# A reserved strip at the top of on-chip memory made 128 bytes smaller, under the weight rings

### Which function is being tuned?

```python
def mixer_a(hn, w_in, w_out, q_gain, k_gain, t5_bias):
    proj = hn @ w_in
...
    y = y.reshape(b, s, BRANCH_WIDTH).astype(hn.dtype) * jax.nn.silu(gate)
    return y @ w_out

def first_block(x, norm_gain, a_w_in, a_w_out, ...):
    for i in range(DEPTH):
        hn = rms_norm(x, norm_gain[i])
...
            y = mixer_a(hn, a_w_in[j], a_w_out[j], a_q_gain[j], a_k_gain[j], t5_bias)
...
            y = mixer_b(hn, b_w_in[j], b_w_out[j], b_q_gain[j], b_k_gain[j], b_rpb[j])
        x = x + y.astype(x.dtype)
    return x
```

### What was edited?

LINE is 16, so that a line is 16 floats, or 64 bytes. The strip edge had 8 + 32 = 40 floats in each partition, 160 bytes, and now has 8 floats, 32 bytes. The tiles that are allocated from the right end after it (w_high, w_low, later merge_w_high and merge_w_low) lie 128 bytes higher.

```diff
@@ -2739,7 +2739,7 @@
         T.X0, T.Y = sb("X0", [P, KT, SEQ]), sb("Y", [P, KT, SEQ])
 
         T.HH, T.HL = (ctx.enter_context(nc.sbuf_tensor(n, [P, KT, SEQ], F32R)) for n in ("h_high", "h_low"))
-        ctx.enter_context(nc.sbuf_tensor("edge", [P, LINE // 2 + 2 * LINE], F32, side="right"))
+        ctx.enter_context(nc.sbuf_tensor("edge", [P, LINE // 2], F32, side="right"))
         rings = ctx.enter_context(ExitStack())
         ring = lambda name, slots: rings.enter_context(nc.sbuf_tensor(name, [P, slots, KT, P], F32R, side="right"))
         T.wh, T.wl = ring("w_high", RING), ring("w_low", RING)
```

### Where does the old version spend its time?

The page is one execution under the profiler, slowest core; times in us unless marked ns, Lnnn a source line. Parts: engine busy times, 40 slices in busy tenths (PEclk is TensorE's granted clock), DMA queues, the critical chain, the costliest instruction groups (busy, mean ns, idle before and its releaser), DMA issues. The chain is left out here.

```text
span 1698.1 us, 30316 instructions
## 1 busy us (share of the span) xinstructions
PE 1578.5 (93%) x12050; PEld 1288.7 (76%) x12050; DVE 813.7 (48%) x1662; ACT 766.4 (45%) x1407; POOL 784.5 (46%) x472
## 2 busy tenths in 40 slices
PE   7899999999999998889999988999978898899997
PEld 4788888888888886667777766676757886688876
DVE  4224342433434345345655434279536764575535
ACT  4535536363544534346556643245664343232222
POOL 4734425262534433364455543425647651365651
PEclk8999999999999999999999998999988999799999
DMA  7413232231323230354544203432000000333331
GB/s 172 120 56 97 74 92 87 66 113 53 112 69 98 64 89 1 94 140 138 152 126 141 79 28 87 117 77 75 26 27 3 3 4 15 87 99 97 89 89 60
DMA packets 247188, 136.60 MB, mean 80 GB/s; under 512 B 24390, under 2 KB 241518, under 8 KB 246999
## 3 DMA queue, kind: packets, MB, share of 16 engines
q1 hardware_dynamic: 220824, 109.19, 23.5%
q10 hardware_dynamic: 26224, 25.47, 5.3%
HBM read 132.11 MB, written 2.52 MB: 79 GB/s over the span
## 5 line engine op out<-in xcount | busy, mean ns | idle before, releaser
L318 PE MATMUL a_proj<-h_low,w_high 128*128 128x512 f32 x472 | 190.1, 403 | 1.5 <-POOL h_low L931 0.8
L912 POOL TENSOR_TENSOR a_sq_low<-a_sq,a_sq_high 128x512 fp32r<-128x512 f32 x48 | 62.0, 1291 | 279.1 <-ACT a_sq_high L764 279.1
L892 POOL TENSOR_TENSOR w_low<-a_w_raw,w_high 128x1024 fp32r<-128x1024 f32 x64 | 158.3, 2474 | 66.3 <-ACT w_high L731 66.3
L320 PE MATMUL a_proj<-h_high,w_high 128*128 128x512 f32 x472 | 185.7, 393 | 0.0
L319 PE MATMUL a_proj<-h_high,w_low 128*128 128x512 f32 x472 | 184.6, 391 | 0.0
L892 POOL TENSOR_TENSOR w_low<-b_w_raw,w_high 128x1024 fp32r<-128x1024 f32 x40 | 103.3, 2584 | 101.0 <-ACT w_high L731 101.0
L318 PE MATMUL b_proj<-h_low,w_high 128*128 128x512 f32 x288 | 116.4, 404 | 1.4 <-POOL h_low L931 0.8
L320 PE MATMUL b_proj<-h_high,w_high 128*128 128x512 f32 x288 | 113.3, 394 | 0.0
L319 PE MATMUL b_proj<-h_high,w_low 128*128 128x512 f32 x288 | 112.8, 392 | 0.0
L812 ACT ACTIVATE a_pt<-a_turned 128x512 f32<-128x512 f32 x64 | 37.8, 591 | 154.2 <-PE a_turned L610 154.2
L318 PEld LDWEIGHTS a_proj<-h_low,w_high 128*128 128x128 f32 x472 | 88.8, 188 | 23.1 <-DVE a_qk L962 3.2
(11 more groups left out here) (451 smaller groups left out, 4306.0 us busy)
## 6 DMA issues: line engine op xcount, KB each, us to landing
a_w_raw<-in_a_w_in_dram SPq DMA_DIRECT2D x78, 512.0 KB, 3.7
b_w_raw<-in_b_w_in_dram SPq DMA_DIRECT2D x30, 512.0 KB, 4.2
b_ada_w<-in_ada_w_dram ACTq DMA_DIRECT2D x24, 512.0 KB, 3.6
f_wt<-in_w_in_dram SPq DMA_DIRECT2D x22, 512.0 KB, 3.8
a_bias<-scr_a ACTq DMA_DIRECT2D x16, 576.0 KB, 4.7
sparse_w_raw<-in_w_in_dram SPq DMA_DIRECT2D x17, 512.0 KB, 3.8
a_w_raw<-in_a_w_out_dram SPq DMA_DIRECT2D x8, 512.0 KB, 3.7
b_w_raw<-in_b_w_out_dram SPq DMA_DIRECT2D x8, 512.0 KB, 3.9
```

Of the source, the lines that this page charges most:

```text
L318: nc.tensor.matmul(out, lh, rl, start=first, stop=False)
L320: return nc.tensor.matmul(out, lh, rh, start=False, stop=last)
L892: nc.gpsimd.tensor_tensor(low(slot_of(b)), raw[:, n % RAW, :, :], high(slot_of(b)), ALU.subtract).then_inc(s_wl, 1)
L912: nc.gpsimd.tensor_tensor(sql[:, :], sq[:, u % 2, :], sqh[:, :], ALU.subtract).then_inc(s_sql, 1)
```

### How fast was the old version?

| | before |
|---|---|
| time, median of 3 runs | 1699.86 us (1694.35 to 1704.79) |
| time of the profiled execution | 1699.86 us |
| span of the profiled execution | 1698.1 us |
| TensorE busy (matmuls) | 1578.5 us, 93% |
| TensorE busy (weight loads) | 1288.7 us, 76% |
| VectorE busy | 813.7 us, 48% |
| ScalarE busy | 766.4 us, 45% |
| GpSimd busy | 784.5 us, 46% |
| mean granted TensorE clock | 0.969 of full speed |

### Did it help?

Slower: a run takes 0.72% more time than it did.

| | before | after |
|---|---|---|
| time, median | 1700.32 us (1694.35 to 1704.79, 6 runs) | 1711.86 us (1710.18 to 1713.44, 6 runs) |
| profiled execution: time, span | 1699.86, 1698.1 us | 1709.94, 1708.1 us |
| TensorE busy (matmuls) | 1578.5 us | 1589.8 us |
| TensorE busy (weight loads) | 1288.7 us | 1289.2 us |
| mean granted TensorE clock | 0.969 | 0.969 |

The change makes the kernel slower by 11.5 us: the ratio is 1.0072 with a 95% interval of 1.0058 to 1.0085. The two programs hold the same instructions in the same order on every engine.

The account below looks back on a forecast made before the run. The prediction took TensorE to set the end, busy 435 of 440 us in layer a. With no instruction, transfer or wait changed, it added nothing: 1699.9 + 0 = 1700 us, range 1689 to 1710.

Parts of the forecast that it names:

- No term to add: Whole kernel: only instructions touching a ring could change duration, and none was expected to; 1699.9 + 0 = 1700 us.
- the slots lie at many places: Ring loads (188 ns) and matmuls (388 to 394 ns): nearly one value across three slots and eight blocks per slot.
- comparison of the merge ring with a tile on the other side of memory: Merge stage: GpSimd's subtraction takes 2402 ns into ring, 2408 into tile; matmuls 399 from ring, 392 from tile.
- A load stays hidden behind the matmul ahead: TensorE weight loads: each ends well within the matmul ahead, so even a somewhat dearer load would add no time.
- The way to a slower end: Ring products: weights' place against moving operand costs 8 ns on each of 3120 matmuls, 1725 us; over 1% slower, 0.08.
- The 7 ns between ring and tile in the merge stage: Merge stage matmuls: shows a cost of such size exists, though a stalled first matmul may explain it.
- the opposite sign: Ring products: the same sum of 8 ns on each of 3120 matmuls, as a gain; over 1% faster, 0.06.
- GpSimd: GpSimd's subtraction: same median, 2408 and 2412 ns, with raw operand in two different buffers; no change expected.

### Why was the prediction wrong?

**The main cause.** The change moved the weight rings by 128 bytes against the activations that TensorE streams with them. The step from one matmul's start to the next grew from 229.5 to 233.1 ns in the products of ring weights with h_high and h_low, some 3240 matmuls, and from 228.7 to 233.0 ns in 312 more, on an engine that sets the end nearly throughout; that makes 3240 x 3.6 + 312 x 4.3 = 13.0 us, and 11.5 us were measured (1700.3 to 1711.9 us). Laid step against step, the two profiled executions differ by 10.1 us: 11.6 us are such longer steps at full clock, 2.6 us are steps in or across stretches at the lower granted clock, and gaps and all other steps gave 4.1 us back. With the activations h_high and h_low moved by 128 bytes too, the step was 229.8 ns and the kernel took 1703.3 us. With the rings left in their old place and the activations alone moved, the step was 233.3 ns and the kernel took 1712.8 us. So the cost comes and goes with the relative place of the two, not with where either lies alone. The merge stage follows this less cleanly than layers a and b, as the last section tells.

**"No term to add", because the slots lie at many places: the step that failed.** The prediction argued that loads and matmuls have nearly one duration although slots and blocks lie at many places. They do not lie at many places in the sense that counts: slots are 4096 bytes apart and the 128x128 tiles in them 512, so all share one place modulo 256 bytes, and the rows could say nothing about a move of 128. The prediction's comparison of the merge ring with a tile on the other side of memory had the same flaw, since both start at 64 modulo 256. A move of the rings by 256 bytes from their changed place changed next to nothing (1713.7 us), and one by 64 bytes gave 1698.6 us. So the term put at nothing measured 3.6 ns for each such matmul. The figures of 388 to 394 ns that were called nearly one value are the minimum and the median of their row; its maximum is 505.

**"A load stays hidden behind the matmul ahead": true of the load, but not enough.** The load takes 188 ns before and after. The distance between matmul starts still moved, with no idle time shown before them. Durations show this unevenly: in layer a the mean of the matmuls of w_high on h_low went only from 403 to 404 ns, in layer b that of w_low on h_high from 392 to 398, while the step went from 229.5 to 233.1 in the two layers together. Here the step is the quantity to read.

**The way to a slower end: right in kind, too large in size.** As the strongest rival to its forecast the prediction named a few ns for each matmul, from the place of weights against the moving operand, and gave 8 ns on 3120 matmuls and 1725 us as its price. That rival is what happened; the term measured 3.6 ns, and some 430 matmuls more had it. The 7 ns between ring and tile in the merge stage, which it took the size from, was no measure of it: in back-to-back stretches both ran at the same step before the change (228.9 and 229.4 ns). The measured 0.7% lies within the 1% that had a chance of 0.86, but only because the term was small: the forecast of no change was wrong, and the range, which ended at 1710 us, was missed by 2 us. With the rings 64 bytes lower than after the change the same term had the opposite sign (1698.6 us, a ratio of 0.9982 to the kernel before), as the prediction had allowed for.

**GpSimd: as predicted.** The subtraction into the ring has a median of 2408 ns before and 2400 after in layer a, and 2412 in both in layer b. The granted clock, for which the prediction had no term, is 0.969 in both over the whole span, but not stretch by stretch: in layer b TensorE stood at the lower level (1.2 GHz) for 5.3 us before and 13.2 us after. Steps in or across such stretches took 3.4 us more there. Whether the longer step brings it about is not shown.

The Trainium skill, SBUF — State Buffer, section "SBUF: two separate sides", states that among the engines only the port pair shared by VectorE and GpSimd causes contention, and that TensorE never waits on anyone. Whoever takes this to mean that moving a tile costs TensorE nothing arrives at the forecast of no change. The runs do not bear that out: the step moved by 3.6 ns with the relative place of the weights and the activations that TensorE itself reads. What in TensorE or its memory makes the difference, no run here shows.

### What carries over to other kernels?

In a kernel bound by back-to-back matmuls with a new weight load for each, count the relative place of the weight tile and the streamed tile (here modulo 256 bytes) among the things that a harmless edit can change; here taking away 128 bytes of padding cost 0.7%, and moving the other operand by the same amount gave it back. Before concluding from a profile that placement doesn't matter, check that the tiles compared really differ in place. Read matmul starts, not durations alone, and compare sums over 24 or more of them. Compare the granted clock stretch by stretch too, as equal means over the span can hide a shift.

### What did the runs show of the hardware?

The difference in what follows is the start of the streamed tile less that of the weight tile, in bytes modulo 256, and a triple is the three matmuls of one high and low product. With 128x512 matmuls and a 128x128 load for each at full granted clock, the steps of a triple took a few repeating rhythms: 226, 229 and 232 ns at a difference of +64 bytes; 226, 227 and 227 at 0; 233, 233 and 234, or 231 and 236 in turn, at -64; and 229, 237 and 238 among others at 128. At the lower level of the clock, 1.2 GHz, such a step took 427 ns. The Trainium skill, TensorE: Matmul & The Clock Gate, section "Wait — 56ns, not 53.3ns?", gives 215.7 ns for a step of back-to-back matmuls of this width. The steps here, each with its load, lay above that in every rhythm seen.

The rhythm isn't a function of the difference alone. In the merge stage products on h from f_w_high, a weight tile outside the rings, have +64 before and after the change, and of 70 triples 63 ran at about 229 ns before, but 49 after, with 18 at 232.5 ns or more. With the rings 64 bytes lower than after the change these products, still at +64, stepped at 232.0 ns on average. In the changed kernel with h moved as well, 72 of 98 triples on the merge ring ran at 233 ns at a difference of +64, where layers a and b ran at 229.4. It looks as if a block can keep the rhythm of the one before it; that reading is not tested.
